# Decode stage: local keys and local probabilities leave the ring of banks, and copies and products change places

**Trace summary.** How to read it: one execution, slowest core, us unless ns; L and a number is a source line. 1 busy time by engine, 2 the same in 40 slices (tenths; PEclk the granted TensorE clock), 3 DMA queues, 4 the chain that set the end, 5 groups by cost and what they waited for, 6 DMA issues and landing times. The chain is left out here.

```text
span 1164.7 us, 25938 instructions
## 1 busy us (share of the span) xinstructions
PE 1017.6 (87%) x9553; PEld 890.4 (76%) x9553; DVE 595.3 (51%) x1304; ACT 486.9 (42%) x982; POOL 83.0 (7%) x59
## 2 busy tenths in 40 slices
PE   7789986775788989888888888879999799999997
PEld 3578874555585868677776767668998799999997
DVE  1500015523675756565665757568547764455433
ACT  3312224733263635445363636263443354443223
POOL 1143410000000000001010000000000000000000
PEclk9789995857899998999999999988999899999999
DMA  9787767318567475756666574556574164443501
GB/s 328 211 301 246 245 239 247 150 50 300 180 203 253 154 257 166 256 169 239 208 218 235 175 260 161 172 165 172 167 233 146 37 217 145 144 144 145 181 0 46
DMA packets 132533, 220.17 MB, mean 189 GB/s; under 512 B 20948, under 2 KB 76753, under 8 KB 127682
## 3 DMA queue, kind: packets, MB, share of 16 engines
q1 hardware_dynamic: 127586, 185.79, 48.4%
q0 software_dynamic: 4896, 33.68, 8.2%
HBM read 210.99 MB, written 12.58 MB: 192 GB/s over the span
## 5 line engine op out<-in xcount | busy, mean ns | idle before, releaser
L1240 PE MATMUL ps<-t_XT,t_slab 128*128 128x128 f32 x1024 | 162.2, 302 | 27.8 <-DVE t_cv L1842 15.6
L1240 PEld LDWEIGHTS ps<-t_XT,t_slab 128*128 128x128 f32 x1024 | 144.4, 214 | 45.4 <-ACT t_PTs L1530 20.6
L103 PE MATMUL ps<-b_uH,b_slabH 128*128 128x320 f32 x480 | 150.7, 314 | 8.8 <-DVE b_uL L2402 5.3
L104 PE MATMUL ps<-b_uL,b_slabH 128*128 128x320 f32 x480 | 150.1, 313 | 0.0
L105 PE MATMUL ps<-b_uH,b_slabL 128*128 128x320 f32 x480 | 149.2, 311 | 0.0
L2290 DVE TENSOR_TENSOR b_slabL<-t_slab,b_slabH 128x2048 fp32r<-128x2048 f32 (+1 forms) x52 | 109.3, 2125 | 64.1 <-ACT b_slabH L2183 64.0
L2183 ACT ACTIVATE b_slabH<-t_slab 128x2048 fp32r<-128x2048 f32 (+1 forms) x52 | 92.3, 1783 | 94.5 <-PE ps L105 87.2
L103 PEld LDWEIGHTS ps<-b_uH,b_slabH 128*128 128x128 f32 x480 | 91.8, 191 | 10.3 <-issue 6.6
L104 PEld LDWEIGHTS ps<-b_uL,b_slabH 128*128 128x128 f32 x480 | 91.8, 191 | 0.0
L105 PEld LDWEIGHTS ps<-b_uH,b_slabL 128*128 128x128 f32 x480 | 91.7, 191 | 0.0
L1240 PE MATMUL ps<-t_XT,t_taps 128*128 128x128 f32 x512 | 87.5, 287 | 0.0
(11 more groups left out here) (396 smaller groups left out, 2025.2 us busy)
## 6 DMA issues: line engine op xcount, KB each, us to landing
t_Kr<-cache_moba_kv SPq DMA_DIRECT2D x132, 256.0 KB, 3.0
t_Vr<-cache_moba_kv SPq DMA_DIRECT2D x124, 256.0 KB, 4.8
t_slab<-w_ada SPq DMA_DIRECT2D x22, 1024.0 KB, 7.9
t_slab<-w_gu SPq DMA_DIRECT2D x22, 1024.0 KB, 5.3
t_slab<-w_in SPq DMA_DIRECT2D x17, 1024.0 KB, 5.7
t_slab<-w_down SPq DMA_DIRECT2D x11, 1024.0 KB, 5.0
t_slab<-cmp_w SPq DMA_DIRECT2D x2, 2048.0 KB
t_wkv<-cache_nsa_win SPq DMA_DIRECT2D x8, 512.0 KB, 3.3
```

Source lines behind the costliest of these rows:

```text
L103: pe.matmul(out, w_high, x_high, start=start, stop=False, **kw)
L104: pe.matmul(out, w_high, x_low, start=False, stop=False, **kw)
L1240: return pe.matmul(out[:, P * j:P * j + P], taps(w, j, lp)[:, P * ht:P * ht + P], XT[:, w, lp, j, :, :].rearrange("p v i -> p (v i)"), sta ...
```

**Timings so far.**

| what | value |
|---|---|
| median of 3 runs | 1169.08 us (1166.57 to 1170.09) |
| profiled execution, its own time | 1166.52 us |
| profiled span | 1164.7 us |
| mean granted TensorE clock | 0.922 |
| TensorE busy (PE) | 1017.6 us, 87% |
| VectorE busy (DVE) | 595.3 us, 51% |
| ScalarE busy (ACT) | 486.9 us, 42% |
| a middle sequence of the decode stage | 436.27 to 498.96 us |

**Computes.**

```python
# MoBA: the gate picks blocks of keys, softmax over the picked ones and the own tokens
gate = q . mean(k over a block);  top 3;  o_a = softmax(q k + alibi, masked) @ v
# NSA, compressed: 32 tokens at a stride of 16 go through a small network
hid = gelu(flat(segments + pe) @ w1 + b1);  ck, cv = hid @ w2 + b2
p_cmp = softmax(q ck);  o_cmp = p_cmp @ cv
# NSA, selected: p_cmp summed over the heads scores the blocks of 64, the best are attended
imp = sum(p_cmp, overlap);  top 13 of 30 and the forced ones;  o_sel = softmax(q k_sel, masked) @ v_sel
# NSA, window: the last 512 cached tokens and the own ones
o_win = softmax(q k_win + alibi, masked) @ v_win
```

**Patch.** The transposed local keys (`win`) and local probabilities (`pwin`) are no longer jobs of the ring: they use `S_WIN` and `H0`, and two placeholders (`rest`) keep the other jobs on their banks. The compressed scores go to `H0` in place of bank 7. The window's maximum and exponential come behind those of the selection. On ScalarE the next sequence's segments, second quarter, are copied ahead of the gelus. On TensorE other products stand between a transposition and the products that use its copy, and the selected scores of the second half go ahead of the key scores. VectorE's list follows.

```diff
+RESTS = [("rest", 0, 0), ("rest", 1, 0)]
+OFF_RING = ("win", "pwin")
+STEADY = (FRONT_JOBS + RESTS + cmp_jobs(0) + sel_jobs(0) + P_JOBS + cmp_jobs(1) + sel_jobs(1)
+          + cmp_jobs(2) + [("values", 0, 0), ("cout", 0, 0)] + sel_jobs(2) + cmp_jobs(3) + sel_jobs(3) + [("final", 0, 0)] + KEY_JOBS)
...
-E_WIN, E_CMP, E_SEL = 1, 2, 3
+E_CMP, E_SEL, E_WIN = 1, 2, 3
...
+    def bank_of(it, job):
+
+        if job[0] in OFF_RING:
+            return S_WIN if job[0] == "win" else H0
+        return ps[RING[on_ring(NSA_JOBS if it is None else jobs_of(it)).index(job) % 4]]
...
             def sequence(it, more):
-                bank = ring(it, ("win", 0, 0))
+                bank = bank_of(it, ("win", 0, 0))
+                pe.wait_ge(scores_taken, it * N_SCORE + 2)
...
-                hidden_values(it, 0, range(0, 4), False)
+                hidden_values(it, 0, range(0, 9), False)
...
                 pe.wait_ge(cmp_act, it * N_ACT_CMP + 2)
+                pe.matmul(H0[0:64, 0:NCMP], qb[:, :], ckT[:, 0:NCMP], start=True, stop=True).then_inc(small_mm, 1)
+                wait_emptied(it, ("win", 0, 0))
+                pe.matmul(S_WIN[0:64, :], qb[:, :], KTw[:, :], start=True, stop=True).then_inc(scored, 1)
+                hidden_values(it, 0, range(9, 14), False)
+                pe.wait_ge(pc_ready, it + 1)
                 pe.wait_ge(small_taken, it * 3 + 1)
-                pe.matmul(ps[7][0:64, 0:NCMP], qb[:, :], ckT[:, 0:NCMP], start=True, stop=True).then_inc(small_mm, 1)
-                wait_emptied(it, ("win", 0, 0))
-                pe.wait_ge(scores_taken, it * N_SCORE + 2)
-                pe.matmul(S_WIN[0:64, :], qb[:, :], KTw[:, :], start=True, stop=True).then_inc(scored, 1)
-                hidden_values(it, 0, range(4, 12), False)
-                pe.wait_ge(pc_ready, it + 1)
...
-                hidden_values(it, 0, range(12, 24), True)
+                hidden_values(it, 0, range(14, 24), True)
...
-                bank = ring(it, ("pwin", 0, 0))
+                bank = bank_of(it, ("pwin", 0, 0))
+                pe.wait_ge(exp_done, it * N_EXP + E_WIN)
...
                 selected_transposes(it, it + 1, 1)
+                moba_values(it, 2)
+                hidden_keys(it, it + 1, 1)
+                segments(2)
                 compressed_values(it)
-                hidden_keys(it, it + 1, 1)
+                selected_scores(it, it + 1, 0)
                 compressed_products(it)
-                moba_values(it, 2)
-                segments(2)
-                selected_scores(it, it + 1, 0)
-                selected_transposes(it, it + 1, 2)
                 hidden_keys(it, it + 1, 2)
                 moba_values(it, 3)
                 moba_own_values(it)
+                selected_transposes(it, it + 1, 2)
                 segments(3)
                 selected_transposes(it, it + 1, 3)
                 final_transposes(it)
+                selected_scores(it, it + 1, 1)
                 key_scores(it, it + 1)
-                selected_scores(it, it + 1, 1)
                 hidden_keys(it, it + 1, 3)
...
         def _(act):
...
                     odd_segments(it, 0, 1)
+                    relay_quarter(it, it + 1, 1)
...
-                if more:
-                    relay_quarter(it, it + 1, 1)
                 for q in (1, 3):
                     probability_copy(act, copy, it, q).then_inc(emptied_act, 1)
+                if more:
+                    keep_quarter(1)
+                    odd_segments(it, 1, 0)
+                    odd_segments(it, 1, 1)
+                    take_transposed_selected(it, 1)
                 act.wait_ge(hid_added, it * N_ADDED + 4)
                 gelu(1, 0)
                 gelu(1, 1).then_inc(cmp_act, 1)
                 if more:
+                    relay_quarter(it, it + 1, 2)
+                    keep_quarter(2)
                     stage_queries(it + 1)
                     pad_queries(it + 1)
-                    keep_quarter(1)
-                    odd_segments(it, 1, 0)
-                    odd_segments(it, 1, 1)
-                    take_transposed_selected(it, 1)
-                    relay_quarter(it, it + 1, 2)
-                    keep_quarter(2)
                     odd_segments(it, 2, 0)
                     odd_segments(it, 2, 1)
-                    take_transposed_selected(it, 2)
                     relay_quarter(it, it + 1, 3)
                     keep_quarter(3)
...
                 if more:
+                    take_transposed_selected(it, 2)
                     odd_segments(it, 3, 0)
...
         def _(dve):
...
                 take_keys(it, 0)
-                dve.wait_ge(small_mm, it * N_SMALL + 1)
+                gate_sums(it, 2)
+                dve.wait_ge(small_mm, it * N_SMALL + 2)
+                dve.tensor_reduce(t["nmax"][:, 0:1], H0[0:64, 0:NCMP], AX.X, ALU.max, negate=True).then_inc(max_done, 1)
...
                 dve.tensor_reduce(t["sstat"][:, 0:1], t["smax"][:, :], AX.X, ALU.max, negate=True).then_inc(max_done, 1)
+                dve.wait_ge(scores_taken, it * N_SCORE + N_SCORE)
+                dve.tensor_reduce(t["nmax"][:, 1:2], Sw[:, :], AX.X, ALU.max, negate=True).then_inc(max_done, 1)
                 add_hidden(it, 1, 0, S_OUT)
-                gate_sums(it, 2)
...
                 add_hidden(it, 1, 1, S_WIN)
-                if more:
-                    turn_keys(it + 1, range(0, 2))
...
+                if more:
+                    turn_keys(it + 1, range(0, 1))
                 dve.wait_ge(out_mm, it * N_OUT + 2)
...
                 if more:
-                    turn_keys(it + 1, range(2, 6))
+                    turn_keys(it + 1, range(1, 4))
                     segment_differences(it, 1, 0)
                     segment_differences(it, 1, 1)
-                    values_copy()
-                    turn_keys(it + 1, range(6, 8))
-                    products_copy()
-                    turn_keys(it + 1, range(8, 12))
+                    turn_keys(it + 1, range(4, 8))
                     segment_differences(it, 2, 0)
                     segment_differences(it, 2, 1)
+                    values_copy()
                     take_selected(it + 1, 0)
-                    turn_keys(it + 1, range(12, 16))
+                    products_copy()
+                    turn_keys(it + 1, range(8, 14))
                     segment_differences(it, 3, 0)
                     segment_differences(it, 3, 1)
+                    turn_keys(it + 1, range(14, 16))
...
                 if more:
+                    take_selected(it + 1, 1)
                     gate_sums(it + 1, 0)
                     gate_sums(it + 1, 1)
-                    take_selected(it + 1, 1)
```

More of the change, by code:

```diff
@@ L983, with counted, on_ring @@
 P_JOBS = [("pmoba", q, 0) for q in range(4)] + [("pown", 0, 0)]
-STEADY = (FRONT_JOBS + cmp_jobs(0) + sel_jobs(0) + P_JOBS + cmp_jobs(1) + sel_jobs(1) + [("values", 0, 0), ("cout", 0, 0)]
-          + cmp_jobs(2) + sel_jobs(2) + cmp_jobs(3) + sel_jobs(3) + [("final", 0, 0)] + KEY_JOBS)
-LAST = FRONT_JOBS + P_JOBS + [("values", 0, 0), ("cout", 0, 0), ("final", 0, 0)]
+RESTS = [("rest", 0, 0), ("rest", 1, 0)]
+OFF_RING = ("win", "pwin")
+STEADY = (FRONT_JOBS + RESTS + cmp_jobs(0) + sel_jobs(0) + P_JOBS + cmp_jobs(1) + sel_jobs(1)
+          + cmp_jobs(2) + [("values", 0, 0), ("cout", 0, 0)] + sel_jobs(2) + cmp_jobs(3) + sel_jobs(3) + [("final", 0, 0)] + KEY_JOBS)
+LAST = FRONT_JOBS + RESTS + P_JOBS + [("values", 0, 0), ("cout", 0, 0), ("final", 0, 0)]
 RING = (0, 1, 2, 3)
-assert len(STEADY) % 4 == len(NSA_JOBS) % 4 == 0
 BY_DVE = KEY_JOBS + [("values", 0, 0), ("cout", 0, 0), ("pown", 0, 0), ("final", 0, 0), ("pmoba", 0, 0), ("pmoba", 2, 0)]
-N_RING = len(STEADY)
+def counted(jobs):
+    return [job for job in jobs if job[0] != "rest"]
+def on_ring(jobs):
+    return [job for job in jobs if job[0] not in OFF_RING]
+assert len(on_ring(STEADY)) % 4 == len(on_ring(NSA_JOBS)) % 4 == 0
+N_RING = len(counted(STEADY))
 N_SCORE, N_SMALL, N_ACT_CMP, N_OUT, N_EXP, N_MAX, N_HIDDEN, N_ADDED, N_STAGED = 3, 4, 4, 2, 7, 4, 3, 4, 6
@@ L1002, in by_act @@
 def by_act(jobs):
-    return [job for job in jobs if job not in BY_DVE]
+    return [job for job in counted(jobs) if job not in BY_DVE]
 PRO_DVE, PRO_ACT = len(by_dve(NSA_JOBS)), len(by_act(NSA_JOBS))
@@ L1082, in nth @@
             return NSA_JOBS.index(job) + 1
-        return it * N_RING + (len(NSA_JOBS) + jobs_of(it).index(job) + 1)
+        return it * N_RING + (len(NSA_JOBS) + counted(jobs_of(it)).index(job) + 1)
+    def bank_of(it, job):
+        if job[0] in OFF_RING:
+            return S_WIN if job[0] == "win" else H0
+        return ps[RING[on_ring(NSA_JOBS if it is None else jobs_of(it)).index(job) % 4]]
     def keys_filled(b):
@@ L1199, in ring @@
             def ring(it, job):
-                jobs = NSA_JOBS if it is None else jobs_of(it)
+                jobs = on_ring(NSA_JOBS if it is None else jobs_of(it))
                 i = jobs.index(job)
-                if i >= 4:
```

(55 more changed lines are left out.)

**Effect.** Change in run time: -5.6%.

The changed kernel takes 1102.06 us (median of 4, 1099.46 to 1105.96) against 1167.82 us in the same comparison: a ratio of 0.9438, with an interval of 0.9404 to 0.9472. That is some 66 us less, where the prediction had 35 and a lower bound of 1114 us.

What follows compares the result with a forecast made beforehand. The prediction took TensorE's chain, with its short waits for VectorE and ScalarE, to bound the decode stage. Waits of 51 us and 16 of clock, less 32 of new waits, gave 35 us: 1134 us, range 1114 to 1153.

Steps and rivals of the forecast that it cites:

- The transpositions of the local keys go to a bank that is free early, and their wait goes: TensorE's wait for the bank of the local keys, 19.1 us in all, should go, and the low clock with it.
- The score sums begin some 4 us earlier, as they no longer wait behind the own scores' reading: Score sums over the queries, at 445.65 us in a middle sequence before the change, could start some 4 us earlier.
- The local probabilities no longer wait for the last bank of key scores: TensorE's wait ahead of the local probabilities, 9.6 us in all, was counted as removed.
- The segment copies ahead of the gelus remove most of the second wait: Copying segments before the gelus removes most of TensorE's 15.6 us wait ahead of the second quarter's hidden products.
- The selected scores fill the gap ahead of the key scores: Selected scores fill TensorE's third gap, ahead of the key scores, 7.0 us in all.
- New waits of about 4 us a pass, 32 us in all: Exposed VectorE selection, compressed products waiting for a late copy, and two key pages ahead of the last copy cost this.
- The selection's chain on VectorE: Top values, mask and maximum are not shortened, and TensorE has less work to hide them; part of the 32 us.
- The low clock gives back 16 us: Behind the first wait the clock is 0.61 over 8.7 us; 2 us a sequence regained, about 16 over eight.
- VectorE as the true bound, 1175 us: If VectorE bounds both halves, waits cost 64 us; one more such wait gives about 1175 us; slower had chance 0.05.

**Why the time fell twice as far as predicted.**

The main cause: in the loop over the sequences TensorE stands still for 37.4 us less, and since it no longer has long gaps it keeps its full clock and does the same products in 25.3 us less; together this is the 62.7 us by which the loop is shorter (433.4 to 370.7 us). With only the first half of a pass changed the kernel took 1126.0 us against 1169.3, with only the second half 1140.3: the loop gained 36.8 and 24.0 us, together 60.8, so the two halves are nearly separate gains and neither is given back in the other.

Point by point:

- **The transpositions of the local keys go to a bank that is free early, and their wait goes.** Right. They waited 2.2 us a pass for VectorE to empty a bank of key scores, and now they follow the hidden products at once. With this wait alone put back into the changed kernel the time was 1126.2 us, 24.1 above 1102.1, and the loop had 15.4 us more idle time and 4.7 us more busy time. So the wait itself was the larger part; the clock fell behind it in two of seven passes only.
- **The score sums begin some 4 us earlier, as they no longer wait behind the own scores' reading.** Right in size, but mostly for another reason: they begin 6.2 us behind the local transpositions instead of 8.0 to 10.8, and the transpositions themselves lost 2.2 us of waiting. With useless products in place of this wait in the kernel before, which kept the clock full behind it and left the order as it was, they already came at 6.7 us. So the clock gave most of the difference, and the new order, without the wait for the own scores, only some 0.5 us.
- **The local probabilities no longer wait for the last bank of key scores.** Right: 8.4 us of waits in the loop are gone.
- **The segment copies ahead of the gelus remove most of the second wait.** Wrong in the word "most". The wait is gone (15.6 us, against two small ones of 7.3 and 4.3 us that came), but only a small part of it for this reason: with the gelus ahead of the copies again the kernel took 1101.3 us, the same as the change, and the waits ahead of the hidden products grew by 4.3 us in the loop. The rest of the second half, the other products between transposition and use together with VectorE's list, is what remains as the cause; these were not taken apart, so which of them did it stays open.
- **The selected scores fill the gap ahead of the key scores.** Wrong. The gap stayed at 1.0 us a pass, because VectorE turned two key pages (1.29 us) ahead of the copy that the key scores wait for. With these pages turned earlier the kernel took 1093.8 us, the loop 365.6 us in place of 370.7, and the wait was gone. The prediction had named the pages as a cost, yet had counted the 7 us of this gap as removed.
- **New waits of about 4 us a pass, 32 us in all.** This is the step that failed. The new waits are 7.3 and 4.3 us, 11.6 in the loop, and 18.7 even if the unfilled gap of 7.1 is put down to them. The larger of the two, ahead of the hidden products, was not among those named; the one ahead of the compressed products was. The selection's chain on VectorE, which was to be exposed, is not: its exponential ends at 430.2 us and the products in front of the transpositions at 431.1, so they hide it. VectorE's share of the loop rose only from 63% to 73% (272.8 of 433.4 us, 271.6 of 370.7).
- **Waits that the sum put at nothing.** The compressed scores waited 4.5 us in the loop for VectorE to read the own scores, and the third quarter's hidden products 4.9 us for ScalarE's copies. Both went, 9.4 us; the sum had counted neither.
- **The low clock gives back 16 us.** Mis-sized: 25.3 us of busy time went in the loop. The prediction took only the stretch behind the first gap, and priced it well: with that gap filled by useless products, seven passes were 14.3 us shorter from the local transpositions to the score sums, where the prediction's 2 us a pass make 14. What it left out are the other 11 us. In the kernel before, the second gap, ahead of the second quarter's hidden products, had a low clock behind it too, in six of the seven passes:

```profile
472.00:475.40 3.40, 3.34 (x16) 3.35 (x17) 1.23 (x3) 0.61 (x2) 0.00 (x0) 0.53 0.99 345
```

The granted clock was 0.53 over these 3.4 us behind a wait of 2.21 us, and the products in them took 3.38 us (472.06 to 475.44), where the same ones take 1.88 in the kernel after; the line was in no row that the sum used. 1.00 is the 2.4 GHz level and 0.5 the 1.2 GHz level, so a stretch at 0.53 ran almost wholly at the lower one.

- **VectorE as the true bound, 1175 us.** It did not come: each half alone gave its own gain, and removing the first half's waits raised the second half's main wait by no more than 1.4 us (15.6 to 17.0).

With the measured terms the sum for the loop closes: five waits gone, 49.0 us, less 11.6 of new ones, is 37.4; and 25.3 of clock make 62.7. The last pass gained 2.1 us more, and the output stage, which the change leaves alone, was 4.3 us longer, within its spread over the runs (381.9 to 386.5 us).

The Trainium skill, in Perfetto Trace Analysis, section Matmul Optimizations, says that the matmul engine scales its power with utilization, and that matmuls should be issued back to back. The traces agree in the main, though what they show is the granted clock: the loop's is 0.94 with 56.7 us of idle time in it, 0.97 with 33.6 and with 44.4 (the two halves alone), and 1.00 with 19.3. But it is 0.99 with 34.7 (the first wait put back), so the sum of the idle time does not set it alone.

**What to carry to other kernels.**

Where a chain of short gaps on the engine that sets the time comes with a lowered clock, add up both over the whole loop, stretch by stretch: length less busy time gives the idle part, and the same instructions at two clocks give the other. Price a suspected new wait from the busy engine's own list, from what it finds idle in front of it, instead of a round number per pass; here the round number cancelled 32 of the 67 us that had been counted as gain (51 of waits and 16 of clock). Read such a stretch in every pass and not in one, as the same wait was followed by the low clock in some passes and not in others. When a product is moved into a gap and the gap stays as long as it was, look one engine further: the releaser's list had moved with it.

**What was not expected of the hardware.**

Filling a gap with useless products kept the clock at 1.00 there in all passes, but in four of the seven passes the clock then fell behind a later and shorter gap: to 0.59 to 0.67 over the 4 us behind 1.20 us of idle time, a place where the kernel before had 1.00 in all seven. So the low clock moved and only 7.6 us were won.

And the same wait did not always bring the low clock. The wait at the local transpositions, 2.2 us in all passes but the first, was followed by 0.57 to 0.67 over 4 us in every pass of the kernel before; when it was put back into the kernel without the other long gaps, it was followed by 0.60 and 0.65 in two of the seven passes of the loop and by 1.00 in the other five. Each of these is read from one execution. In them a gap had no fixed price in clock: with fewer other gaps in the pass, the same gap lowered it less often.
